# Expert weights: the down weights of a block are issued from ScalarE's DMA queue

**Trace summary.** How to read it: one execution, slowest core, us unless ns; L and a number is a source line. 1 busy time by engine, 2 the same in 40 slices (tenths; PEclk the granted TensorE clock), 3 DMA queues, 4 the chain that set the end, 5 groups by cost and what they waited for, 6 DMA issues and landing times. The chain is left out here.

```text
span 3428.7 us, 37322 instructions
## 1 busy us (share of the span) xinstructions
PE 2938.1 (86%) x12832; PEld 1906.0 (56%) x12832; DVE 1341.5 (39%) x2369; ACT 794.0 (23%) x1393; POOL 513.7 (15%) x604
## 2 busy tenths in 40 slices
PE   6999888898998999699876888887587986888886
PEld 4888664476856888477653333333365843333333
DVE  4776575664117675612231111111458822111112
ACT  3332323343313322222220000000325711000000
POOL 0111140005400011131301111111310000111110
PEclk9999999758999999899977999998698997999997
DMA  4666421101223566411026999999010024999997
GB/s 162 220 220 220 155 98 50 37 0 63 97 103 137 196 214 236 152 50 49 25 94 238 400 400 403 397 401 358 29 62 1 0 100 175 404 402 396 402 401 291
DMA packets 117463, 671.63 MB, mean 196 GB/s; under 512 B 16398, under 2 KB 20878, under 8 KB 51984
## 3 DMA queue, kind: packets, MB, share of 16 engines
q1 hardware_dynamic: 77456, 542.37, 40.6%
q0 software_dynamic: 33600, 104.90, 8.7%
q10 hardware_dynamic: 6336, 23.50, 1.8%
HBM read 672.52 MB, written 24.38 MB: 203 GB/s over the span
## 5 line engine op out<-in xcount | busy, mean ns | idle before, releaser
L811 PE MATMUL bank<-big 128*64 128x512 f32 x1040 | 482.8, 609 | 105.5 <-DMA big<-in_w 103.8
L814 PE MATMUL bank<-big 128*64 128x512 f32 x1040 | 485.0, 611 | 0.0
L1792 DVE TENSOR_TENSOR big<-big,bank 64x512 f32<-64x512 f32 x65 | 44.9, 692 | 919.0 <-ACT big L1229 919.0
L811 PEld LDWEIGHTS bank<-big 128*64 128x64 f32 x1040 | 139.0, 140 | 418.6 <-issue 416.5
L826 PE MATMUL bank<-big 128*64 128x512 f32 x1040 | 288.8, 707 | 44.4 <-DVE big L1796 44.4
L1524 DVE SCALAR_TENSOR_TENSOR tabs<-tabs,tmp 128x1024 f32<-128x1024 f32 x160 | 193.2, 1222 | 175.3 <-DMA tabs<-in_wm 174.4
L537 PE MATMUL bank<-act_low 128*128 128x512 f32 (+1 forms) x480 | 166.1, 363 | 47.9 <-POOL u_split L2081 25.5
L2096 POOL DMA_DIRECT2D tabs<-in_wm x160 | 84.8, 530 | 743.2 <-DVE tabs L1524 742.4
L826 PEld LDWEIGHTS bank<-big 128*64 128x64 f32 x1040 | 83.4, 160 | 201.1 <-issue 199.7
L537 PE MATMUL bank<-u_split,w_high 128*128 128x512 f32 x448 | 179.1, 400 | 8.2 <-ACT w_high L1089 8.2
L537 PE MATMUL bank<-act_high,w_high 128*128 128x512 f32 x438 | 175.7, 401 | 10.8 <-POOL u_split L2118 10.8
(11 more groups left out here) (339 smaller groups left out, 5408.4 us busy)
## 6 DMA issues: line engine op xcount, KB each, us to landing
big<-in_w SPq DMA_DIRECT2D x402, 1024.0 KB
slot<-in_w SPq DMA_DIRECT2D x100, 1024.0 KB, 4.8
tabs<-in_wm POOLq DMA_DIRECT2D x160, 512.0 KB, 4.8
slot<-in_wd SPq DMA_DIRECT2D x16, 1408.0 KB, 6.8
big<-yb ACTq DMA_DIRECT2D x20, 512.0 KB, 4.8
rows<-big ACTq DMA_DIRECT2D x10, 512.0 KB, 2.6
lat<-in_x SPq DMA_DIRECT2D x1, 2048.0 KB, 9.5
out<-lat SPq DMA_DIRECT2D x4, 512.0 KB, 3.2
```

Source lines behind the costliest of these rows:

```text
L811: ga = nc.tensor.matmul(bank[0][lo, :], xT[:, 4 * c + k, :], wslot[c][:, k * EF:(k + 1) * EF], **flags)
L814: mm = nc.tensor.matmul(bank[0][hi, :], xT[:, 4 * c + k, :], wslot[2 + c][:, k * EF:(k + 1) * EF], **flags)
L1792: nc.vector.tensor_tensor(hmul[MB:2 * MB, :], hsil[MB:2 * MB, :], bank[0][MB:2 * MB, :], ALU.mult).then_inc(q["h_ready"], 1)
```

**Old kernel.**

- time, median of 3 runs: 3428.01 us (3425.63 to 3429.47)
- the profiled execution: its own time: 3430.5 us
- the profiled execution: span: 3428.7 us
- TensorE busy: 2938.1 us (86%)
- VectorE busy: 1341.5 us (39%)
- ScalarE busy: 794.0 us (23%)
- granted TensorE clock, mean: 0.907 of full speed
- queue q1: MB, share of 16 DMA engines: 542.37, 40.6%
- queue q10: MB, share of 16 DMA engines: 23.50, 1.8%
- queue q0 (software): MB, share of 16 DMA engines: 104.90, 8.7%

**Computes.**

```python
def expert_block(args):
    xblk, e = args
    return (jax.nn.silu(xblk @ w1[e]) * (xblk @ w3[e])) @ w2[e]

yb = lax.map(expert_block, (xb, block_exp)).reshape(R, D)
```

**Change tried.** The two loads of the down weights leave SyncE's program; ScalarE issues them, for block b+1, between the end of the down product of block b and its copy of y. Their condition (w2_done), their slots and their semaphores stay as they were. SyncE keeps the first load of all six slots and the loads of gate and up.

```diff
-                def up(b):
+                def gate_up(b):
                     e = sp.value_load(exp_i[0:1, bass.ds(b, 1)], min_val=0, max_val=NE - 1)
                     for c in ORDER[:4]:
                         sp.wait_ge([mdone[l][0], q["gate_full"], mdone[l][1], q["up_full"]][c], b)
-                        load(c, e)
-
-                def down(b):
-                    e = sp.value_load(exp_i[0:1, bass.ds(b, 1)], min_val=0, max_val=NE - 1)
-                    sp.wait_ge(q["w2_done"], b)
-                    for c in ORDER[4:]:
                         load(c, e)
...
-                up(1)
-                down(1)
+                gate_up(1)
                 with sp.Fori(2, last + 1) as b:
-                    up(b)
-                    down(b)
+                    gate_up(b)
...
-                def copy_y(b, first=False):
+                w2 = d["w2"].rearrange("l e (p h k) f -> (l e) h p k f", h=2, p=P)
+
+                def copy_y(b, first=False, more=True):
+
+                    if more:
+                        e = act.value_load(exp_i[0:1, bass.ds(b + 1, 1)], min_val=0, max_val=NE - 1)
                     act.wait_ge(q["w2_done"], b + 1)
+                    if more:
+                        for c in range(2):
+                            act.dma_start(wslot[4 + c].rearrange("p (k f) -> p k f", k=2),
+                                          w2[bass.ds(e + l * NE, 1), c].rearrange("e p k f -> (e p) k f")).then_inc(mload[l][4 + c], 16)
                     if not first:
                         act.wait_ge(q["y_written"], 16 * b)
                     nc.scalar.activation(ysb, bank[4][:, :], ACT.Copy).then_inc(q["y_ready"], 1)
...
-                copy_y(last)
+                copy_y(last, more=False)
```

**Forecast.** The prediction took the 16 DMA engines to bound the expert stages; with no byte moved, 65 blocks x 0 us = 0 gave 3428 us, range 3405 to 3458 (faster 0.23, same 0.47, slower 0.30).

**Outcome.** Change in run time: +0.46%.

| | before | changed |
|---|---|---|
| time, median | 3429.29 us (3420.52 to 3433.18) | 3444.10 us (3438.19 to 3447.47) |
| ratio, 95% interval | | 1.0046 [1.0034, 1.0058] |
| span of the profiled execution | 3428.7 us | 3445.6 us |

The changed kernel is slower by 0.46%. The experts hold all of it: from the first silu to the start of the last copy of y, layer one went from 540.1 to 550.5 us and layer two from 513.4 to 520.2, together 17.2 us, where the spans differ by 16.9.

What follows compares the result with a forecast made beforehand.

Steps and rivals of the forecast that it cites:

- The bound: Expert stages: the 16 DMA engines bind, share 1.01 and 1.00 at 401 and 399 GB/s; TensorE busy about 86 of 100 us.
- ScalarE off the path: Expert blocks: two issues ahead of ScalarE's copy of y cost nothing; idle about 8 us before, y needed 11.24 us after it.
- as long as the engines never run empty, the sum is 0 us per block: Expert blocks: gate and up land later, down weights earlier, the block keeps its bytes over rate; 65 x 0 = 0.
- the rival: Expert blocks: delayed gate and up free buffers late, engines idle, 0.5 us lost in each of 65 blocks, 3461 us; slower 0.30.
- the even balance: Expert blocks: later gate and up against earlier down weights gives 0 us per block; same time, chance 0.47.

**Why the prediction was wrong.**

**The bound was right.** The prediction took the DMA engines as the bound of the experts, at a share of 1.01 and about 400 GB/s. They are; that is why 1.5% less rate over 65 blocks of 16.7 us (1086 us) is 16 us, as much as the whole loss (3444.1 against 3429.3 us, 14.8 us).

**ScalarE off the path: right.** It said that two more issues on ScalarE cost nothing, since that engine idles about 8 us between its steps. With the issues behind the copy of y the kernel took 3441 us, no quicker beyond the noise than as changed; with all six loads of a block on ScalarE's queue it took 3432.7 us against 3430.5 before, no difference beyond its interval.

**The step that failed is "as long as the engines never run empty, the sum is 0 us per block".** They did run empty: within the experts the equivalent of 22.8 us of all 16 engines instead of 7.0 us (the time with fewer than 16 packets under way, from the traces' packet records). On one queue, down weights issued at the end of a down product stand behind the gate and up halves that TensorE needs sooner. On two queues they share the engines with them: in one stretch the down weights had 83% of the engines while TensorE stood 3.87 us for the second halves of gate and up. That lateness came back as its opposite in the next block. In bouts, blocks of 16.7 us became pairs of about 14 to 15 and 19 to 20 us, and where the gate and up loads had landed before the down product freed its slots, the engines had nothing to move: in one such place for 1.5 us outright. Over the experts the DMA share fell from 1.01 to 0.99, while the packets of the hardware queues took no longer in sum (1451 against 1454 us). That is the main cause: loads on two hardware queues overtake each other, and the bottleneck idles about 16 us more, as much as the loss.

The runs show that it is the two queues: all loads from ScalarE's queue, no loss; gate and up from ScalarE and down from SyncE, the loss again (3444.5 us). Idle time and loss also rise together over the profiled executions (us; the experts from the first silu to the last copy of y, both layers):

| kernel | idle of the 16 engines | experts |
|---|---|---|
| before | 7.0 | 1053.5 |
| all loads from ScalarE's queue | 9.0 | 1053.5 |
| as changed, issues behind the copy of y | 16.0 | 1060.0 |
| gate and up from ScalarE, down from SyncE | 22.3 | 1068.2 |
| as changed | 22.8 | 1070.7 |

Most of the changed kernel's idle time, 15.8 of 22.8 us, lies in eight blocks, each behind one of about 19 to 20 us, and in all eight the down product ran in part at a granted clock of 0.50 and took 5.0 to 6.7 us instead of 3.65. (No block of the kernel before idled 1 us; with all loads from ScalarE's queue three did, 5.0 us together.) The lower clock so probably has a part in it, which no run took apart. It also stays open whether two queues that carry the same sequence of loads would cost as much: a kernel built so took 3538.1 us, but there TensorE waited 171.5 us for gathered tokens.

**Why it swings** is a sketch that no run tested by itself. Let the gate and up halves need r us of transfer when the down weights are issued, let the rest of a block take c, and its bytes D. On one queue the halves land after r, the block takes c + r, and the next r is D - c whatever it was: a disturbance is gone after one block. Shared evenly, they land after 2r, the block takes c + 2r, and the next r is D - c - r: a late block makes the next one early by as much, without damping, and an r that would be below zero is idle time. The traces bear it out in part: before, a block of 19.5 us was followed by one of 15.0 and then by 16.4 to 17.0, while with two queues the first bout ran 20.6, 13.7, 19.7, 14.0 us; but then it faded (17.5, 16.4, 17.1) and came back, and not all the stretches looked at were shared evenly.

**The size of the rival.** The prediction named delayed gate and up loads that end in idle engines as its strongest way to slower, with an estimated 0.5 us lost per block and 3461 us; it measured 0.23 us per block (14.8 us over 65) and 3444 us. The mechanism stood in the text, though the engines idled not in the delayed blocks (0.12 us at most in each of the 18 long ones) but in the early ones behind them. The mistake was to rank it below the even balance without asking whether a late block corrects itself.

The Trainium skill, "DMA: Bandwidth & Descriptors", section "Issuing engines are not separate DMA queues", says that DMAs of different issuing engines run on the same 16 engines and interleave, and that issuing from several only saves the sequencer's time. The trace agrees that nothing is gained: in the changed kernel the expert stages ran at 392 and 394 GB/s, before at 398 and 400. What interleaving takes from the order of a full stream the section does not say; here it cost 0.46%.

**What to carry to other kernels.**

Where the DMA engines are the bottleneck and every buffer is reloaded as soon as it is free, keep the loads on one queue, in the order in which they are needed: the queue is then the schedule, and here a disturbed block corrected itself within two blocks. Before loads are moved to another queue, ask which load will be made late by the one that no longer stands behind it, and what that late one releases. Look also at small transfers on a software queue: beside two evenly filled hardware queues they took 1.0 to 1.4 us longer to land here. And where an engine frees buffers for the bottleneck, look at its granted clock behind each long wait.

**What the runs showed of the hardware.**

Two hardware queues did not share evenly at once. SyncE issued gate and up loads at 2209.03 us, while ScalarE's down weights were in transfer; from 2209.5 to 2212.0 us the changed kernel's queues list has one entry (packets, MB, share):

```profile
q10 hardware_dynamic: 144, 1.05, 100.2%
```

By the packet records q1's first packet came at 2212.33 us, 3.3 us after the issue; the down weights issued at 2219.29 us, while q1 kept the engines busy, had theirs after 3.8 us, those issued at 2205.60 us, while q1 was running out, after 1.0 us. The shares were 51.8% of q1 and 43.3% of q10 from 2226.5 to 2231.5 us. Filled alike, as in the kernel with one half of every pair on each queue, they ran level, here from 2205 to 2210 us:

```profile
q10 hardware_dynamic: 146, 1.07, 51.1%
q1 hardware_dynamic: 145, 1.06, 50.9%
```

The Trainium skill, "DMA: Bandwidth & Descriptors", section "Queues, rings and completion order", says that an engine goes round the queues that have work, a packet of several descriptors at a time; the level shares agree. The 2.5 us in which one queue had everything are nine packet records for each engine; whether that was one such turn or a late start of the other queue's load, no run shows.

In the kernel with evenly filled queues an indirect transfer of GpSimd took 1.0 to 1.4 us longer to land (medians), while gather and scatter were issued in turn 9 to 10 us apart; the blocks of layer one became 18.3 us long on average. That the landing time alone did it was not tried.
